# High-part products first at the feed-forward entries, inverse roots spread by the identity, and half chunks on two queues at the start

## The diff under test

At an entry the first two x chunks are now multiplied by their high part alone (`by_high`), for slot 0's gate and up and slot 1's gate, and by the low part afterwards (`by_low`). In every slot the gate's 512-wide products with the high weights come first, and then the eight with the low weights. The first down chunk goes part by part over all eight outputs. The inverse roots are spread by a product of a broadcast column with the identity, where before ScalarE made a diagonal and TensorE multiplied it by ones. On VectorE the second half of slot 1's front moves behind the squares, and the subtraction of slot 0's back moves behind the hidden product. At the start the first front comes in four pieces, x and the parameters come partly on ScalarE's queue, 14 products on ones run ahead of the first real product, and the order of casts and subtractions is interleaved anew. Two pairs of semaphores become one each; the diff is cut to its core.

```diff
+    def first_load(self, sp, piece, came):
+        at = slice(piece * HALF, (piece + 1) * HALF)
         sp.dma_start(self.raw[0][:, 0, at], self.dram[0][:, at]).then_inc(came, 16)
-    def hi_half(self, act, parity, c, came, count, done):
-
-        act.wait_ge(came, count)
-        at = slice(c * CH, (c + 1) * CH)
-        self.nc.scalar.copy(self.hi[0][:, parity, at], self.raw[0][:, parity, at]).then_inc(done, 1)
-
-    def lo_half(self, dve, parity, c, came, count, done):
+    def first_hi(self, act, piece, came, done):
+        act.wait_ge(came, 16)
+        at = slice(piece * HALF, (piece + 1) * HALF)
+        self.nc.scalar.copy(self.hi[0][:, 0, at], self.raw[0][:, 0, at]).then_inc(done, 1)
+    def first_lo(self, dve, piece, came, count, done):
         dve.wait_ge(came, count)
-        at = slice(c * CH, (c + 1) * CH)
+        at = slice(piece * HALF, (piece + 1) * HALF)
         dve.tensor_tensor(
-            self.lo[0][:, parity, at], self.raw[0][:, parity, at],
-            self.hi[0][:, parity, at].bitcast(F32), ALU.subtract).then_inc(done, 1)
+            self.lo[0][:, 0, at], self.raw[0][:, 0, at],
+            self.hi[0][:, 0, at].bitcast(F32), ALU.subtract).then_inc(done, 1)
...
     else:
         nc.scalar.activation(s.rms[:, 0:TT], s.py[0][:, 0:TT], ACT.Sqrt, bias=s.eps[:, 0:1],
                              scale=1.0 / D).then_inc(s.rms_ready, 1)
-    act.wait_ge(s.rcol_ready, n + 1)
-    for i in range(TT):
-        last = nc.scalar.activation(s.diag[:, i * P:(i + 1) * P], s.ident[:], ACT.Copy,
-                                    scale=s.rcol[:, i:i + 1])
-    last.then_inc(s.diag_ready, 1)
...
-    w.hi_half(act, 0, 0, s.gate0_came, 16, s.gate0_hi)
+    w.first_hi(act, 0, s.lead_came[0], s.lead_hi)
     xh(2)
     xh(3)
-    w.hi_half(act, 0, 1, w.loaded[0][0], 16, w.hi_done[0])
-    for k in range(4, KD):
-        xh(k)
+    w.first_hi(act, 2, s.lead_came[1], s.lead_hi)
+    w.first_hi(act, 1, s.lead_came[2], s.lead_hi)
+    xh(4)
+    xh(5)
+    w.first_hi(act, 3, w.loaded[0][0], w.hi_done[0])
+    xh(6)
+    xh(7)
+    w.round_half(act, 0, 1, 0, s.half_hi)
     for p in range(KD // 2):
         squares(s, 0, p)
-    w.round_half(act, 0, 1, 0, s.half_hi)
     w.round_half(act, 0, 1, 1, w.hi_done[0])
-    w.round_hi(act, 1, 0, 0)
     root(s, 0)
...
-def enter(s, w, n, came, between=None):
+def enter(s, w, n, came):
...
     add(0)
     add(1)
-    if between is not None:
-        between()
     low(0)
     add(2)
     low(1)
...
+    w.first_lo(nc.vector, 0, s.lead_hi, 1, s.lead_lo)
     dve.wait_ge(s.x_came[1], 16)
     dve.sem_inc(s.x_ready, 1)
-    w.lo_half(nc.vector, 0, 0, s.gate0_hi, 1, s.gate0_lo)
     low(2)
     low(3)
+    w.first_lo(nc.vector, 2, s.lead_hi, 2, s.lead_lo)
+    w.first_lo(nc.vector, 1, s.lead_hi, 3, s.lead_lo)
     dve.wait_ge(s.x_came[2], 16)
     dve.sem_inc(s.x_ready, 1)
-    dve.wait_ge(s.x_came[3], 32)
+    low(4)
+    low(5)
+    w.first_lo(nc.vector, 3, w.hi_done[0], 1, w.split[0])
+    dve.wait_ge(s.x_came[3], 16)
     dve.sem_inc(s.x_ready, 1)
-    w.lo_half(nc.vector, 0, 1, w.hi_done[0], 1, w.split[0])
-    for k in range(4, KD):
-        low(k)
+    low(6)
+    low(7)
...
+def column_rows(s, bank, first):
+    for i in range(TT):
+        last = s.nc.tensor.matmul(
+            bank[:, i * P:(i + 1) * P],
+            s.rcol[:, first + i:first + i + 1].to_broadcast([P, P]), s.ident[:])
+    last.then_inc(s.rows_done, 1)
 def spread_rows(s, n):
-    s.nc.tensor.wait_ge(s.diag_ready, spread_count(n))
-    s.nc.tensor.matmul(s.py[1][:, 0:T], s.ones[:], s.diag).then_inc(s.rows_done, 1)
+    s.nc.tensor.wait_ge(s.rcol_ready, n + 1)
+    column_rows(s, s.py[1], 0)
 def spread_first(s, n):
-    s.nc.tensor.wait_ge(s.diag_ready, spread_count(n) + 1)
-    s.nc.tensor.matmul(s.py[3][:, 0:T], s.ones[:], s.first_diag).then_inc(s.rows_done, 1)
+    s.nc.tensor.wait_ge(s.rcol_ready, n + 1)
+    column_rows(s, s.py[3], TT)
...
+def by_high(s, bank, part, k):
+    nc = s.nc
+    hi, lo = part
+    cols = slice(k * P, (k + 1) * P)
+    nc.tensor.matmul(bank[:, T:2 * T], hi[:, cols], s.xh[:, k], start=k == 0, stop=False)
+    nc.tensor.matmul(bank[:, 0:T], lo[:, cols], s.xh[:, k], start=False, stop=False)
+def by_low(s, bank, part, k):
+    hi, _ = part
+    s.nc.tensor.matmul(bank[:, 0:T], hi[:, k * P:(k + 1) * P], s.xl[:, k], start=False, stop=False)
 def ffn_up(s, w, base, slot):
-    for c in range(2):
-        part = w.chunk(s.nc.tensor, base, slot, c)
-        bank = (s.pj, s.pa)[c][slot % 2]
-        for k in range(KD):
-            last = by_both(s, bank, part, k)
-        w.taken(last, c)
+    pe = s.nc.tensor
+    gate, bank = w.parts(slot, 0), s.pj[slot % 2]
+    pe.wait_ge(w.hi_done[0], base + slot + 1)
+    for k in range(KD):
+        s.nc.tensor.matmul(bank[:], gate[0][:, k * P:(k + 1) * P],
+                           s.xlh[:, k].rearrange("p j t -> p (j t)"), start=k == 0, stop=False)
+    pe.wait_ge(w.split[0], base + slot + 3)
+    for k in range(KD):
+        last = s.nc.tensor.matmul(bank[:, 0:T], gate[1][:, k * P:(k + 1) * P], s.xh[:, k],
+                                  start=False, stop=k == KD - 1)
+    w.taken(last, 0)
+    part, bank = w.parts(slot, 1), s.pa[slot % 2]
+    for k in range(KD):
+        last = by_both(s, bank, part, k)
+    w.taken(last, 1)
...
+    three = ((s.pj[0], gate0), (s.pa[0], up0), (s.pj[1], gate1))
+    for k in range(2):
+        pe.wait_ge(s.xh_ready, KD * n + k + 1)
+        for bank, part in three:
+            if k == 0 and part is gate1:
+                pe.wait_ge(s.half_split, HALF_AT[n] + 1)
+            by_high(s, bank, part, k)
+    for k in range(2):
+        wait_x(s, n, k)
+        for bank, part in three:
+            by_low(s, bank, part, k)
+    if n == X2:
+        pe.wait_ge(s.joint_ready, 2)
+    for k in range(2, KD):
         wait_x(s, n, k)
         last_gate = by_both(s, s.pj[0], gate0, k)
         last_up = by_both(s, s.pa[0], up0, k)
-        if k == 0:
-            pe.wait_ge(s.half_split, HALF_AT[n] + 1)
         last = by_both(s, s.pj[1], gate1, k)
         if k == KD - 1:
             w.taken(last_gate, 0)
             w.taken(last_up, 1)
             w.taken(last, 0)
         if n == X2:
-            if k == 0:
-                pe.wait_ge(s.joint_ready, 2)
-            elif k in JOINT_AT:
+            if k in JOINT_AT:
...
+WARM = 14
 def ffn_start(s, w):
     pe = s.nc.tensor
     gate0, up0 = w.parts(0, 0), w.parts(0, 1)
     gate1, up1 = w.parts(1, 0), w.parts(1, 1)
-    pe.wait_ge(s.gate0_lo, 1)
+    def high(bank, part, k):
+        s.nc.tensor.matmul(bank[:], part[0][:, k * P:(k + 1) * P],
+                           s.xlh[:, k].rearrange("p j t -> p (j t)"), start=k == 0, stop=False)
+    def low(bank, part, k):
+        return s.nc.tensor.matmul(bank[:, 0:T], part[1][:, k * P:(k + 1) * P], s.xh[:, k],
+                                  start=False, stop=k == KD - 1)
+    for _ in range(WARM):
+        s.nc.tensor.matmul(s.py[3][:, 0:P], s.ones[:], s.ones[:])
+    pe.wait_ge(s.lead_hi, 1)
     for k in range(2):
         wait_x(s, 0, k)
+        high(s.pj[0], gate0, k)
+    pe.wait_ge(s.lead_lo, 1)
+    for k in range(2):
+        low(s.pj[0], gate0, k)
+    for k in range(2, 4):
+        wait_x(s, 0, k)
         by_both(s, s.pj[0], gate0, k)
-    pe.wait_ge(w.split[0], 3)
-    for k in range(2):
+    pe.wait_ge(s.lead_lo, 2)
+    for k in range(4):
         by_both(s, s.pa[0], up0, k)
-    for k in range(2, KD):
-        wait_x(s, 0, k)
-        last_gate = by_both(s, s.pj[0], gate0, k)
-        last_up = by_both(s, s.pa[0], up0, k)
+    pe.wait_ge(s.lead_lo, 3)
+    for pair in (4, 6):
+        for k in (pair, pair + 1):
+            wait_x(s, 0, k)
+            last_gate = by_both(s, s.pj[0], gate0, k)
+        pe.wait_ge(w.split[0], 3)
+        for k in (pair, pair + 1):
+            last_up = by_both(s, s.pa[0], up0, k)
     w.taken(last_gate, 0)
     w.taken(last_up, 1)
-    mean_squares(s, 0)
+    pe.wait_ge(s.half_hi, HALF_AT[0] + 1)
+    for k in range(KD):
+        high(s.pj[1], gate1, k)
     pe.wait_ge(s.half_split, HALF_AT[0] + 1)
     for k in range(KD):
-        last = by_both(s, s.pj[1], gate1, k)
+        last = low(s.pj[1], gate1, k)
     w.taken(last, 0)
+    mean_squares(s, 0)
+    pe.wait_ge(w.hi_done[0], 2)
+    for k in range(KD):
+        high(s.pa[1], up1, k)
+    pe.wait_ge(s.ident_came, 16)
+    spread_rows(s, 0)
     pe.wait_ge(w.split[0], 4)
     for k in range(KD):
-        last = by_both(s, s.pa[1], up1, k)
-        if k == 1:
-            spread_rows(s, 0)
+        last = low(s.pa[1], up1, k)
     w.taken(last, 1)
...
+FIRST_DOWN = (0, 1, 4, 5, 6, 7, 2, 3)
+def ffn_first_down(s, w, base, slot, h_count, n):
+    nc, pe = s.nc, s.nc.tensor
+    hi, lo = w.parts(slot, 2)
+    par, rows = slot % 2, spread_count(n)
+    pe.wait_ge(w.hi_done[1], base + slot + 1)
+    pe.wait_ge(s.hh_done, h_count)
+    for c in FIRST_DOWN:
+        if c == 2:
```

(113 more changed lines are left out.)

2 lines of the change are left out of this document (removed).

## What the kernel has to compute

```python
def swiglu_ffn(x, g, w_gu, w_down):          # 1024 -> 2 x 2816 -> 1024
    h = rms_norm_2(x, g)                     # x * rsqrt(mean(x*x) + eps) * g
    gate, up = jnp.split(h @ w_gu, 2, axis=-1)
    return (jax.nn.silu(gate) * up) @ w_down
...
for l in range(2):
    x = x + 0.5 * swiglu_ffn(x, ffn1_norm[l], ffn1_w_gu[l], ffn1_w_down[l])
    h = rms_norm_2(x, mix_norm[l])
    x = x + hybrid_mixer(h, ...)
    x = x + 0.5 * swiglu_ffn(x, ffn2_norm[l], ffn2_w_gu[l], ffn2_w_down[l])
```

## Where the time went without the edit

| what | value |
|---|---|
| median of three runs | 2309.7 us (2308.81 to 2310.12) |
| profiled execution, and its span | 2308.23 us, 2306.4 us |
| TensorE busy | 2286.8 us (99%) |
| VectorE busy | 1835.0 us (80%) |
| ScalarE busy | 1151.5 us (50%) |
| mean of the 16 DMA engines' queue, weights and inputs | 51.6% |
| granted TensorE clock over the run | 1.0 |
| TensorE waits for the low weights of the first chunk | 9.0 us once, 1.1 us once |
| TensorE waits for the low part of x at an entry | 1.0 us in all, 3 times |
| TensorE waits for the low part of hidden | 0.3 us, once |

### Its profile

How to read it: one execution, slowest core, us unless ns; L and a number is a source line. 1 busy time by engine, 2 the same in 40 slices (tenths; PEclk the granted TensorE clock), 3 DMA queues, 4 the chain that set the end, 5 groups by cost and what they waited for, 6 DMA issues and landing times.

```text
span 2306.4 us, 42275 instructions
## 1 busy us (share of the span) xinstructions
PE 2286.8 (99%) x16096; PEld 2089.4 (91%) x16096; DVE 1835.0 (80%) x2987; ACT 1151.5 (50%) x1533; POOL 4.8 (0%) x10
## 2 busy tenths in 40 slices
PE   8999999999999999999999999999999999999999
PEld 7998999999998999999999888999999998889998
DVE  7788568778888558877878887887798788878877
ACT  5445465445444565434443676654354347656443
POOL 0000000000000000000000000000000000000000
PEclk9999999999999999999999999999999999999999
DMA  6555445555555435555556433455555554334654
GB/s 242 187 191 202 152 149 192 191 187 169 191 191 201 165 132 190 200 191 164 191 185 198 173 140 121 165 192 184 187 175 191 190 170 173 125 123 168 214 187 131
DMA packets 76383, 407.61 MB, mean 177 GB/s; under 512 B 9216, under 2 KB 9872, under 8 KB 43776
## 3 DMA queue, kind: packets, MB, share of 16 engines
q1 hardware_dynamic: 75936, 405.78, 51.6%
q0 software_dynamic: 208, 0.49, 0.1%
q10 hardware_dynamic: 144, 0.04, 0.0%
HBM read 405.23 MB, written 1.05 MB: 176 GB/s over the span
## 4 chain that ended last, share of the span: by engine, by line
PE 94%; DVE 4%; issue 1%; ACT 1%; DMA 1%; SPq 0%; DVEq 0%; ACTq 0%
PE ps_proj L571 14%; PE ps_aux L571 14%; PE ps_y L213 10%; PE ps_y L215 10%; PE ps_y L214 10%; PE ps_proj L576 7%; PE ps_aux L576 7%; PE ps_proj L213 5%; PE ps_proj L215 5%; PE ps_proj L214 5%; PE ps_y L1663 1%; PE ps_aux L1696 1%; PE ps_y L1674 1%; DVE w_lo_front L111 1%; DVE w_lo_back L111 0%
## 5 line engine op out<-in xcount | busy, mean ns | idle before, releaser
L111 DVE TENSOR_TENSOR w_lo_front<-w_raw_front,w_hi_front 128x2048 fp32r<-128x2048 f32 x242 | 553.3, 2286 | 60.3 <-ACT w_hi_front L89 58.1
L89 ACT CAST w_hi_front<-w_raw_front 128x2048 fp32r<-128x2048 f32 x242 | 462.0, 1909 | 190.7 <-PE ps_aux L571 161.1
L571 PE MATMUL ps_proj<-xt_lo_hi,w_hi_front 128*128 128x512 f32 x1408 | 511.8, 394 | 10.0 <-DVE w_lo_front L139 9.0
L571 PE MATMUL ps_aux<-xt_lo_hi,w_hi_front 128*128 128x512 f32 x1408 | 511.7, 394 | 1.1 <-DVE w_lo_front L139 1.1
L213 PE MATMUL ps_y<-hidden_lo,w_hi_back 128*128 128x256 f32 x1408 | 396.9, 282 | 0.8 <-DVE hidden_lo L761 0.3
L215 PE MATMUL ps_y<-hidden_hi,w_hi_back 128*128 128x256 f32 x1408 | 396.5, 282 | 0.0
L214 PE MATMUL ps_y<-hidden_hi,w_lo_back 128*128 128x256 f32 x1408 | 396.0, 281 | 0.0
L576 PE MATMUL ps_aux<-xt_lo_hi,w_lo_front 128*128 128x256 f32 x1408 | 371.6, 283 | 0.0
L576 PE MATMUL ps_proj<-xt_lo_hi,w_lo_front 128*128 128x256 f32 x1408 | 369.2, 282 | 0.0
L89 ACT CAST w_hi_back<-w_raw_back 128x1024 fp32r<-128x1024 f32 x252 | 265.0, 1052 | 190.6 <-PE ps_y L215 148.7
L701 ACT ACTIVATE silu_gate<-silu_gate 128x256 f32<-128x256 f32 x176 | 73.7, 419 | 493.6 <-DVE silu_gate L738 493.6
(11 more groups left out here) (395 smaller groups left out, 3703.8 us busy)
## 6 DMA issues: line engine op xcount, KB each, us to landing
w_raw_front<-in_stream SPq DMA_DIRECT2D x252, 1024.0 KB, 4.9
w_raw_back<-in_stream SPq DMA_DIRECT2D x252, 512.0 KB, 3.7
m_rel_bias<-in_rel_bias SPq DMA_DIRECT2D x2, 2048.0 KB, 8.8
m_params<-in_params SPq DMA_DIRECT2D x2, 656.0 KB, 4.3
x<-in_x SPq DMA_DIRECT2D x4, 256.0 KB, 6.1
w_raw_front<-in_stream SPq DMA_DIRECT2D x2, 512.0 KB, 6.0
out<-x SPq DMA_DIRECT2D x3, 256.0 KB, 2.2
m_dft_time<-in_dft_t POOLq DMA_DIRECT2D x1, 256.0 KB, 3.6
```

What stands on the lines that cost most here:

```text
L89: self.nc.scalar.copy(self.hi[part][:, parity], self.raw[part][:, parity]).then_inc(self.hi_done[part], 1)
L111: eng.tensor_tensor(self.lo[part][:, parity], self.raw[part][:, parity], self.hi[part][:, parity].bitcast(F32), ALU.subtract).then_inc(sel ...
L571: return nc.tensor.matmul(bank[:], hi[:, cols], s.xlh[:, k].rearrange("p j t -> p (j t)"), start=k == 0, stop=k == KD - 1)
```

## On the chip

The kernel needs nearly the same time, 0.13% less.

The changed kernel takes 2306.26 us (median of 20 runs, 2305.95 to 2309.14) and the kernel before 2309.57 us (20 runs, 2308.57 to 2310.34). The ratio is 0.9987, with a 95% interval of 0.9981 to 0.9993: faster by 3.3 us, where 8.2 us had been forecast. The profiled execution took 2306.44 us. Its span is 1.79 us shorter than that of the traced execution of the kernel before (2304.64 against 2306.43 us), so the two traces show only that part of the 3.3 us.

A forecast was written before the change was run, and what follows sets the result against it. TensorE, busy 99% of the span, was taken to bound the kernel; 2309.7 less 4 (start), 3 (entries) and 1 (grouping) gave 2301.7 us. It predicted 2301.5 us, range 2296 to 2306.

The forecast's parts named there:

- the grouped products: Gate products grouped by high and low part: cost as alternating, a few nanoseconds either way over 1,344 pairs; perhaps 1 us gained.
- the start: Before the first loop: quarter loads on two queues let products begin near 7 us; 4 us gained of roughly 6.
- The two losses: At the start: first real product waiting until 9.00 us, then pairs at the lower clock until about 15.4; roughly 6 us.
- such feeding: At the start: feeding by ScalarE and VectorE and the second slot's arrival then bind, so 4 of roughly 6 us count.
- the raised clock: At the start: 14 products on ones raise the clock before real products, which otherwise take 0.64 us a pair.
- The entries: Feed-forward entries: high products fill holes, first down product waits no longer; three give 2 us, four behind mixers about 1.
- The feared loss: Back-part subtraction delays third slot's low part, starving TensorE at eight entries; grouped products 5 ns a pair slower: 2313 us; slower 0.03.

## Looking back

### Why the prediction was right in its direction and wrong in its size

The kernel got faster by 3.3 us (2309.57 to 2306.26 us), and 8.2 us had been forecast, 2301.5 us with a range of 2296 to 2306 us. The main cause of what was measured: TensorE, which bounds the kernel, starts its last product 3.88 us sooner in the traces, by an earlier start and shorter feed-forward entries less 1.62 us for slower loops, and 2.09 us of that are lost at the end, where a fetch of TensorE's instructions at 2301.12 us meets the store of the result. The traces differ by the 1.79 us that are left, the medians by 3.3 us. With 64 instructions more in TensorE's program, all of them fulfilled waits, this fetch falls inside the last loop, and the same kernel takes 2304.15 us, 5.4 us below the kernel before. The terms that missed, by size: the grouped products by 2.6 us, the end by 2.1 us, the start by 1.5 us.

- **The start, forecast at 4 us, gave 2.54 us.** Products do begin at 7.24 instead of 9.00 us, and at the full clock. The two losses held less than the forecast's 6 us to begin with: 2.0 us between 7 and 9.00 us, and eight pairs at 0.64 instead of 0.35 us, 2.3 us more. But two waits then took 1.6 us: 0.65 us for the chain of squares, behind the arrival of the second slot at 12.76 us, and 0.96 us for the first hidden product. The forecast had named such feeding as the new bound and sized it too small. It also gave too much to the raised clock: without the products on ones the loop starts at most 0.56 us later, at 26.21 us, since the slow products hide behind the same chain. The other 2 us of the start's gain belong to the smaller pieces on two queues, the new order of the casts and the spreading by the identity together; no run parts these.
- **The entries, forecast at 3 us, gave 3.6 us.** The hole of 0.5 us behind the last down product went from 0.61 to 0.12 us between starts at three entries, and the hole ahead of the first down product went too. With the later entries put back as they had been, the last product starts 2.38 us later, and the three waits for the low part of x return.
- **The grouped gate products, forecast to gain 1 us, cost 1.62 us.** This is the step that failed most. The forecast took the pace of the grouped order from rows of the alternating one, said that a few nanoseconds a pair might go either way, and then entered a gain of 1 us for which no row stood. A slot takes 8.449 us instead of 8.440 us, some 1.1 ns a pair, and a loop 171.7 us instead of 171.55. (The loops hold 1,280 grouped pairs, not the 1,344 of the forecast.) It is not the wait that the change puts in the middle: with one wait at the head the slot takes 8.450 us. Grouping the up products too leaves it at 8.448 us. So the order of the products costs it; why, stays open.
- **The mixers, not in the sum, took 0.64 us more** over four of them in the two traces. That is not shown to be the change: the kernel before has 789.90 and 790.10 us in its two traces, and six kernels with the changed entries or variants of them have 790.11 to 790.54 us. The highest is the changed kernel's own trace, in which the granted clock fell in the last mixer.
- **The end, not in the sum, took 2.09 us more.** This step failed next to it: the forecast summed TensorE and put the way from its last product to the end of the span at no change, without a reason. With the change, a piece of TensorE's program is fetched during the store; 64 instructions more move that fetch into the last loop and bring the end back from 5.69 to 3.61 us.
- **The feared loss did not come.** The subtraction of the first slot's back, moved behind the hidden product, does end the third slot's low part about 0.8 us after the loop has started, as the forecast's strongest case for a slower kernel said. The gate's high products cover it. Where the gate waits for the low part first, TensorE waits 5.1 us at eight loops and the kernel takes 2312.83 us, slower than before (2309.48 us in the same series).

On instructions the Trainium skill, in "Runtime: NRT & Kernel Launch", section "Instruction fetch mechanics", says that they come in blocks of 16 KiB, 256 instructions, over a DMA queue that the sequencer drives, and that the cost of crossing a block is "mostly hidden". The trace agrees on the size (65 pieces, 1.06 MB), and no wait of TensorE in it ends with one; but the 65th costs 2.1 us at the store. On how it costs, the Trainium skill, in "DMA: Bandwidth & Descriptors", section "Queues, rings and completion order", says that each DMA engine takes turns between the queues for which it has work. The trace fits this, without showing the turns themselves: one engine of 16 is left with a part of the store after the piece (share 0.06).

What stays open: why the kernel with grouped up products, whose TensorE program is as long as the changed one's, met no late fetch in its trace; why the grouped order is slower; and 0.8 to 1.5 us of the 3.3 us, by which the medians of the two kernels lie further apart than their traces.

### What to carry to other kernels

Where one engine is busy 99% of the span, sum its time stretch by stretch, but put the way from its last instruction to the end of the span into the sum as well: a store of a few microseconds can be caught by a fetch of instructions that a longer program brings. When a change gains less than its parts, look at the last microseconds of the DMA view before looking for lost overlap. Products by the high part first are good for covering a low part that comes late, here 0.8 us a loop, and cost some 9 ns a slot where nothing comes late, so they would belong into the slots that need them alone; that form was not run.

### What the runs showed of the hardware

A late instruction piece of 16 KB cost 2.1 us, twice as long as it took to fetch (1.06 us): from 2302.2 to 2303.8 us, after the piece, one engine's share of the store was still to be done.

The granted clock falls to half, the level of 1.2 GHz, for some 3.4 us in single executions, in four of the eight that were traced. In the execution traced with grouped up products, the view by windows reads (length, TensorE busy, clock, DMA share, GB/s):

```profile
1080.00:1090.00 10.00, 10.00 (x77) 1.00 0.32 105
...
1090.60:1093.90 3.30, 3.30 (x12) 0.50 0.00 0
```

TensorE had been busy ahead of it, by the records. It fell into the entry of the fifth feed-forward block, from its first product to its down product 17.25 us instead of 15.68. In the traced execution of the changed kernel a like fall stands elsewhere:

```profile
1973.40:1976.80 3.40, 3.40 (x17) 0.50 0.00 0
```

There, in the last mixer, it cost little: the waits that follow are shorter, and the mixer took 234.30 us, where three traces of the same mixer without a fall in it have 233.89 to 233.95 us.
